# Down blocks finished by token rows, and the last four weight units by a table of plain and split quarters

**Profiler page.** One profiled execution on the slowest core, in us unless ns is written; L12 is line 12 of the kernel. 1 busy time (PEld: TensorE's weight loads), 2 busy tenths in 40 slices (PEclk: granted clock), 3 DMA queues, 4 the chain that ended last, 5 costly groups with the idle time before them and its releaser, 6 DMA issues.

```text
span 876.3 us, 8868 instructions; the slowest of 8 cores (857.4 to 876.3 us)
## 1 busy us (share of the span) xinstructions
PE 779.3 (89%) x3412; PEld 619.4 (71%) x3412; DVE 692.7 (79%) x530; ACT 593.9 (68%) x512; POOL 63.9 (7%) x62
## 2 busy tenths in 40 slices
PE   8999999999998999999997798888788878777776
PEld 6788888877777888887775576666667667555554
DVE  4995767789988653798984979988999787777874
ACT  5845675669866563787764777777787667666662
POOL 3630001000000000000220510000000000000000
PEclk9888888899999999999998999999999997999998
DMA  8974986878999999899999799999999999999994
GB/s 264 328 228 152 306 286 240 266 251 266 335 320 308 325 312 331 278 343 343 339 331 359 243 340 346 349 323 346 340 348 327 348 342 344 328 346 343 343 329 152
DMA packets 42090, 270.52 MB, mean 309 GB/s; under 512 B 4928, under 2 KB 5696, under 8 KB 10560
## 3 DMA queue, kind: packets, MB, share of 16 engines
q1 hardware_dynamic: 41760, 269.90, 92.0%
q10 hardware_dynamic: 288, 0.06, 0.0%
HBM read 269.42 MB, written 0.52 MB: 308 GB/s over the span
## 4 chain that ended last, share of the span: by engine, by line
PE 42%; DVE 25%; DMA 22%; ACT 6%; issue 4%; SPq 1%; ACTq 0%; DVEq 0%
DMA raw<-w_stream 22%; DVE w_lo L935 21%; PE light_ps L1346 8%; PE light_ps L1347 7%; ACT w_hi L677 5%; PE heavy_ps L1245 3%; PE heavy_ps L1243 3%; PE heavy_ps L1244 3%; PE heavy_ps L1266 2%; PE heavy_ps L1267 2%; PE heavy_ps L1268 2%; PE heavy_ps L1257 1%; PE heavy_ps L1259 1%; PE heavy_ps L1258 1%; PE heavy_ps L1283 1%
## 5 line engine op out<-in xcount | busy, mean ns | idle before, releaser
L935 DVE TENSOR_TENSOR w_lo<-raw,w_hi 128x2048 fp32r<-128x2048 f32 (+1 forms) x265 | 562.5, 2156 | 132.5 <-ACT w_hi L677 131.7
L677 ACT ACTIVATE w_hi<-raw 128x2048 fp32r<-128x2048 f32 (+1 forms) x265 | 468.2, 1793 | 144.0 <-PE light_ps L1347 68.8
L1346 PE MATMUL light_ps<-w_hi,act 128*128 128x512 f32 x416 | 175.1, 421 | 40.2 <-DVE w_lo L935 35.7
L1347 PE MATMUL light_ps<-w_lo,act 128*128 128x512 f32 x416 | 168.0, 404 | 0.0
L1346 PEld LDWEIGHTS light_ps<-w_hi,act 128*128 128x128 f32 x416 | 81.3, 195 | 72.0 <-DVE w_lo L935 56.2
L1346 PE MATMUL light_ps<-w_hi,hidden 128*128 128x512 f32 x172 | 72.2, 420 | 28.9 <-DVE w_lo L935 28.6
L1347 PEld LDWEIGHTS light_ps<-w_lo,act 128*128 128x128 f32 x416 | 81.5, 196 | 15.6
L1346 PE MATMUL light_ps<-w_hi,h 128*128 128x512 f32 x192 | 81.2, 423 | 0.3 <-DVE w_lo L935 0.3
L1347 PE MATMUL light_ps<-w_lo,h 128*128 128x512 f32 x192 | 78.9, 411 | 0.0
L1347 PE MATMUL light_ps<-w_lo,hidden 128*128 128x512 f32 x172 | 68.4, 398 | 0.0
L1346 PEld LDWEIGHTS light_ps<-w_hi,hidden 128*128 128x128 f32 x172 | 32.8, 191 | 47.9 <-DVE w_lo L935 41.7
(11 more groups left out here) (213 smaller groups left out, 1001.7 us busy)
## 6 DMA issues: line engine op xcount, KB each, us to landing
raw<-w_stream SPq DMA_DIRECT2D x241, 1024.0 KB, 16.3
raw<-w_stream SPq DMA_DIRECT2D x28, 256.0 KB, 13.1
raw<-x_t SPq DMA_DIRECT2D x3, 1024.0 KB, 13.2
raw<-mem_rows SPq DMA_DIRECT2D x2, 1024.0 KB, 8.9
raw<-mem_t SPq DMA_DIRECT2D x4, 512.0 KB, 12.5
raw<-x_t SPq DMA_DIRECT2D x4, 256.0 KB, 7.2
x<-x_own SPq DMA_DIRECT2D x1, 512.0 KB, 12.6
out_t<-t SPq DMA_DIRECT2D x4, 128.0 KB, 1.9
```

What stands on the lines that cost most here:

```text
L677: return nc.scalar.activation(dst, src, ACT.Copy, **kw)
L935: return nc.vector.tensor_tensor(dst, a, b, op)
L1346: mm(dst, tokens, hi, start=k == 0, stop=False)
L1347: last = mm(dst, tokens, lo, start=False, stop=k == end)
```

**Starting point.**

| | us |
|---|---|
| time, median of 3 runs (lowest to highest) | 880.2 (869.27 to 885.47) |
| profiled execution, span of the slowest core (core 2) | 876.3 |
| spans of the 8 cores in it | 857.4 to 876.3 |
| PE busy (3412 matmuls) | 779.3 (89%) |
| DVE busy | 692.7 (79%) |
| ACT busy | 593.9 (68%) |
| weights and inputs read | 269.42 MB, 308 GB/s |

**Reference program.**

```python
x = x + (gates[:, :, 0] * y_a + gates[:, :, 1] * y_b) @ w_out    # two attention branches, gated
x = x + memory_cross_attention(rmsnorm(x, norm_cross_g), mem_n, w_xq, w_xkv, w_xo)
g, u = jnp.split(rmsnorm(x, norm_ffn_g) @ w_gu, 2, axis=-1)
x = x + (silu(g) * u) @ w_down
return rmsnorm(x, final_norm_g)      # x * rsqrt(mean(x * x) + 1e-6) * gain
```

**Change tried.** The results of a Down block are no longer turned. TensorE adds the residual into the high rows of the block's PSUM bank by four f32 matmuls with the identity behind the block's first unit; ScalarE copies the low rows (64 x 512) to SBUF, and VectorE adds them to the high rows ("merge"). ScalarE squares each row with a running sum, so that the root is one number per token row. The final gains are spread over rows by a matmul of ones with a diagonal matrix that GpSimd makes, and GpSimd multiplies them in. The last block does copy, merge, square and gain in two halves, and the output is stored as rows, one of the four stores from ScalarE's queue. Of the 16 quarters of the last four units, ten are plain and six split, in the order of a table. The diff is cut of declarations and of the host's side.

```diff
@@ -118,11 +118,20 @@
+FIRST_TAIL = UNITS - 4
+TAIL = [(0, 0, True), (0, 1, True), (0, 2, True), (0, 3, True),
+        (1, 0, False), (1, 1, False), (1, 2, False), (2, 0, True), (1, 3, False),
+        (2, 1, True), (2, 3, True), (2, 2, False),
+        (3, 1, True), (3, 0, False), (3, 2, True), (3, 3, True)]
+TAIL_SPLIT = sorted((n, b) for n, b, plain in TAIL if not plain)
+assert len(TAIL) == 16 and len(set(part[:2] for part in TAIL)) == 16
+TAIL_LAST = [max(at for at, part in enumerate(TAIL) if part[0] == n) for n in range(4)]
+assert TAIL_LAST == sorted(TAIL_LAST)
+
+
 
 SLOTS, LATE_SLOTS = 4, 0
 HI_AHEAD = 0
...
@@ -259,11 +268,17 @@
 for i, (kind, n) in enumerate(BLOCKS):
     e = end_of(kind, n)
     gap = 3 if i < NUMBER["branch_a", 0] else 1 if kind == "x_out" else 2
-    if (kind, n) in (("x_q", 0), ("down", 3)):
+    if (kind, n) == ("x_q", 0):
         gap = 0
     elif n == 3 and kind in ("branch_b", "out", "x_out"):
         gap = 1
     stage(e, "copy", i)
+    if kind == "down":
+        stage(end_of("ffn_up", FB - 1) + 3 * n + 3, "gains", n)
+        stage(e, "merge" if n < NB - 1 else "end", n)
+        if n < NB - 1:
+            stage(e + 1, "squares", n)
+        continue
     stage(e + gap, "turn", i)
     if kind in ("branch_b", "out", "x_out"):
...
@@ -280,9 +295,6 @@
 stage(TURN["mem", 7], "x_kv_out", 1)
 stage(TURN["mem", 7], "x_values")
 stage(end_of("x_out", 3) + 3, "norm", 1)
-for n in range(NB - 1):
-    stage(end_of("down", n) + 5, "sums", n)
-stage(end_of("down", 3), "norm", 2)
 
 
...
@@ -505,6 +525,14 @@
             for b in BANKS[name, n]:
                 eng.wait_ge(drained[b], EMPTIED[name, n][b] + 1)
 
+
+        def final_rows(n):
+
+            return (t, x)[n // 2][0:T, :, :].rearrange("p k t -> p (k t)")[:, BW * (n % 2):BW * (n % 2 + 1)]
+
+        def low_rows(n):
+
+            return light_ps[T:2 * T, NUMBER["down", n] % 2, :], y[NUMBER["down", n] % 2][0:T, :]
 
         def diagonal(n):
...
@@ -583,9 +611,9 @@
                 if (kind, i) == ("unit", OWN_BEHIND):
                     sp_.wait_ge(unit_done, TURN["v", 6] + 1)
                     sp_.dma_start(x[:], xOwn).then_inc(own_in, 16)
-            for n in range(NB):
-                sp_.wait_ge(out_ready, n + 1)
-                sp_.dma_start(out[:, NB * n:NB * (n + 1), :], t[:, NB * n:NB * (n + 1), :]).then_inc(stored, 16)
+            for n in range(1, NB):
+                sp_.wait_ge(out_ready, n)
+                sp_.dma_start(out[:, n, :], final_rows(n) if n < NB - 1 else gain_rows[:, n, :]).then_inc(stored, 16)
             sp_.wait_ge(stored, 16 * NB)
 
...
@@ -648,21 +676,37 @@
 
                         pool.wait_ge(swa_max, 2)
                         nc.gpsimd.tensor_tensor(pr[:], pr[:], over_keys(stat_a[:, 3, :]), ALU.mult).then_inc(swa_ready, 1)
+                    elif name == "gains":
+
+                        if i == 0:
+                            pool.wait_ge(x_turned, 4)
+                        else:
+                            pool.wait_ge(gains_done, i)
+                        nc.gpsimd.tensor_tensor(
+                            gain_diag, over_tiles(ident[:], NB),
+                            par[:, G_FINAL + NB * i:G_FINAL + NB * (i + 1)].unsqueeze(2).broadcast_to([P, NB, P]),
+                            ALU.mult).then_inc(diag_ready, 1)
+                    elif name == "squares":
+
+                        pool.wait_ge(row_squared, i + 1)
+                        drained_by(pool, "gains", i)
+                        nc.gpsimd.tensor_tensor(final_rows(i), final_rows(i), gain_rows[:, i, :], ALU.mult)\
+                            .then_inc(weighted, 1)
+                    elif name == "end":
+
+                        drained_by(pool, "gains", i)
+                        for c in range(2):
+                            cols = slice(c * BW // 2, (c + 1) * BW // 2)
+                            pool.wait_ge(merged, i + c + 1)
+                            nc.gpsimd.tensor_tensor(gain_rows[:, i, cols], final_rows(i)[:, cols], gain_rows[:, i, cols],
+                                                    ALU.mult).then_inc(weighted, 1)
                     if name != "turn":
                         continue
                     kind, n = BLOCKS[i]
-                    tiles_ = slice(NB * n, NB * n + NB)
                     if kind in ("out", "x_out"):
 
                         drained_by(pool, "turn", i)
                         add_squares(kind, n)
-                    elif kind == "down":
-
-                        drained_by(pool, "turn", i)
-                        pool.wait_ge(tiles_squared, n + 1)
-                        pool.wait_ge(act_lo, TO_END)
-                        nc.gpsimd.tensor_tensor(t[:, tiles_, :], x[:, tiles_, :], over_tokens(G_FINAL + NB * n, NB),
-                                                ALU.mult).then_inc(gained, 1)
 
         @block.scalar
...
@@ -771,11 +815,32 @@
                 elif name == "norm":
 
                     ac.wait_ge(stat_done, 2 + n)
-                    dst = (rstd_rows[0], rstd_rows[1], rstd_own)[n]
-                    src = bank_of("norm", n)[:, 0:2] if n < 2 else heavy_ps[:, 0, 0:T]
-                    sqrt(dst[:], src).then_inc(drained[BANKS["norm", n][0]], 1)
-                    if n < 2:
-                        nc.scalar.preload_act_table_set(("natural_log_exp_and_others", "sigmoid_and_others")[n])
+                    sqrt(rstd_rows[n][:], bank_of("norm", n)[:, 0:2]).then_inc(drained[BANKS["norm", n][0]], 1)
+                    nc.scalar.preload_act_table_set(("natural_log_exp_and_others", "sigmoid_and_others")[n])
+                elif name == "gains":
+                    ac.wait_ge(unit_done, end_of("ffn_up", FB - 1) + 1)
+                    ac.wait_ge(gains_done, n + 1)
+                    copy(gain_rows[:, n, :], bank_of("gains", n)[0:T, :]).then_inc(drained[BANKS["gains", n][0]], 1)
+                elif name == "squares":
+
+                    ac.wait_ge(merged, n + 1)
+                    nc.scalar.activation(low_rows(n)[1], final_rows(n), ACT.Square, accum_out=row_sums[:, n:n + 1])\
+                        .then_inc(row_squared, 1)
+                elif name == "end":
+                    for c in range(2):
+                        cols = slice(c * BW // 2, (c + 1) * BW // 2)
+                        ac.wait_ge(merged, n + c + 1)
+                        last = nc.scalar.activation(low_rows(n)[1][:, cols], final_rows(n)[:, cols], ACT.Square,
+                                                    accum_out=row_sums[:, n + c:n + c + 1])
+                        last.then_inc(row_squared, 1)
+                    ac.wait_ge(row_squared, NB + 1)
+                    ac.wait_ge(base_ready, 1)
+                    nc.scalar.activation(row_rstd[:], row_sums[:, NB:NB + 1], ACT.Sqrt, bias=row_base[:, 1:2], scale=1.0 / D)\
+                        .then_inc(rooted, 1)
+                    ac.wait_ge(weighted, 1)
+                    ac.wait_ge(rstd_out, 1)
+                    link(copy(final_rows(0), final_rows(0), scale=row_rstd[:, 0:1]))
+                    ac.dma_start(out[:, 0, :], final_rows(0)).then_inc(stored, 16)
                 elif name == "x_kv_out":
                     ac.wait_ge(rstd_ready, 2)
...
@@ -807,10 +872,18 @@
             def copy_block(i):
 
                 kind, n = BLOCKS[i]
-                if i >= 2:
+                if kind == "down" and n >= 2:
+                    ac.wait_ge(merged, n - 1)
+                elif i >= 2:
                     ac.wait_ge(turned, i - 1)
                 ac.wait_ge(unit_done, end_of(kind, n) + 1)
-                if kind == "kv_a":
+                if kind == "down":
+                    src, dst = low_rows(n)
+                    pieces = 1 if n < NB - 1 else 2
+                    for c in range(pieces):
+                        cols = slice(c * BW // pieces, (c + 1) * BW // pieces)
+                        copy(dst[:, cols], src[:, cols]).then_inc(copied, 1)
+                elif kind == "kv_a":
                     ac.wait_ge(rstd_ready, 1)
                     copy(kv_a[:], light_ps[:, i % 2, :], scale=rstd_col[:, 0, 0:1]).then_inc(copied, 1)
...
@@ -892,12 +965,15 @@
                 while done < len(ON_ACT) and ON_ACT[done][0] <= i:
                     do_stage(*ON_ACT[done][1])
                     done += 1
-                if STREAM[i] == LAST:
-                    continue
-
                 if AFTER_TURN[i] >= 0:
                     ac.wait_ge(unit_done, AFTER_TURN[i] + 1)
-                if i in IN_PARTS:
+                if i >= FIRST_TAIL:
+                    for n_, b in TAIL_SPLIT:
+                        if n_ == i - FIRST_TAIL:
+                            cols = slice(BW * b, BW * (b + 1))
+                            ac.wait_ge(part_in[IN_PARTS.index(i)][b], 16)
+                            copy(w_hi[SLOT[i]][:, cols], src[:, cols]).then_inc(tail_hi, 1)
+                elif i in IN_PARTS:
                     for b in range(NB):
```

(155 more changed lines are left out.)

**Predicted.** The weight stream was taken to bound the last blocks and TensorE the very end; 2.0 us more there and 3.3 us less in the finish gave about 1.3 us less, 878 us, range 868 to 885.

**Effect.** New time over old: 1.015, so slower.

| | before | changed |
|---|---|---|
| median of 6 runs, us | 874.87 | 885.11 |
| all six, us | 869.27, 869.40, 869.54, 880.20, 885.47, 920.28 | 880.42, 882.61, 884.99, 885.23, 887.54, 887.91 |
| profiled execution, span, us | 876.3 (core 2) | 880.8 (core 0) |
| PE busy, us (matmuls) | 779.3 (3412) | 780.9 (3388) |
| DVE, ACT, POOL busy, us | 692.7, 593.9, 63.9 | 688.0, 596.4, 77.0 |

The ratio is 1.015, with a 95% interval of 1.0118 to 1.0182: slower, by 13 us. It compares the fast runs of each kernel alone (by their times 882.61 us at the median beside 869.40), and the medians of all six differ by 10 us. Both rows of times scatter by far more than the change's own terms because in some executions one or more pairs of cores is granted a lower TensorE clock.

What follows compares the result with a forecast made beforehand.

Steps and rivals of the forecast that it cites:

- the work at the blocks' ends is hidden by the weight stream: First three Down blocks: added matmuls, gain rows, merges and squares cost no time, as the weight stream bounds there.
- The forecast's way to a slower kernel: Block-end work delays raw-buffer release; stream pauses some 5 us at each of four blocks: 900 us; slower by over 2%: 0.03.
- the table costs TensorE 2.0 us: Last four units: six more plain quarters at 0.40 us add 2.4 us; less small waits, TensorE ends some 2.0 us later.
- the finish gives back 3.3 us: After the last matmul: copy to first scaling takes 2.6 us in place of 5.9, so 3.3 us less.
- the other scalings and the stores remain: End of the kernel: scalings after the first and the output stores stay as before; no time was entered for them.
- the sum of -1.3 us: Whole kernel: 2.0 us more for TensorE's end and 3.3 less in the finish, about 1.3 us or 0.15% less.
- smaller than the spread of the runs before: Whole kernel: the gain of about 1.3 us is less than the earlier runs' scatter, 869 to 885 us.

Runs made afterwards that it cites:

- the first comparison: Changed kernel against the kernel before, six runs each: medians 885.11 and 874.87 us, ratio 1.015.
- the session after it: First chip: changed kernel again, finish by rows alone, and table alone on the kernel before; medians 904.17, 878.52 and 888.63 us, kernel before 882.00.

**Why the prediction was wrong.**

The forecast was 878 us, 1.3 us less than before, with a range of 868 to 885; measured were 885.1 us, and a ratio of 1.015 (1.0118 to 1.0182).

**Main cause.** The 13 us are not spent by the changed instructions. They are the granted clock of one or more pairs of neighbouring cores, and in the traces of the first comparison the time is lost in the first 190 us, where both programs are the same. In the profiled execution of the changed kernel cores 0 and 1 had a clock of 0.81 from 20 to 160 us and got through 480 matmuls from 40 to 160 us, where core 4 at 0.99 got through 542. They first wrote `hidden` (the operand of the Down blocks) at 528.4 and 527.3 us, the six other cores at 511.5 us in the mean, when only one changed instruction, GpSimd's first diagonal of gains, had run, and long after the slow stretch. They ended at 880.8 and 875.1 us and set the time; the others ended at 860.6 to 866.7. The kernel before has such pairs too: its cores 2 and 3 came to the same point at 528.7 and 528.1 us, its other six at 510.2. All six runs of the changed kernel in the first comparison fell at 880 us or more, and in each the core that ended last had a mean clock of 0.910 to 0.936; three of six runs of the kernel before fell at 869. When the changed program was run again beside the kernel before, an execution without a slowed pair took 870.8 us, and the cores with a mean clock of 0.955 or more ended at 863.2 us in the mean with either kernel. On two further chips, where all cores of every profiled execution were slowed alike in the first 200 us, it took 905.6 us beside 904.6, and 902.3 beside 900.3, which is 0.1 and 0.2%.

**What stays open.** Whether the changed kernel meets such pairs more often than the kernel before, or drew more of them by chance. In the first comparison and the session after it, the programs with the table of plain quarters had 2 of 17 times under 873 us, those without it 8 of 17; the changed program's second median was even 2.5% above the kernel before beside it (904.2 and 882.0 us). In that session 14 of 44 pairs were slowed in the programs with the table and 9 of 44 in those without. On a third chip, whose executions also fall into a lower and an upper group, those with the table were in the lower one in 3 of 13, those without in 3 of 17. The counts are too small to decide. No mechanism was seen by which the last 12 us of a program would change the clock of its first 190.

**That the work at the blocks' ends is hidden by the weight stream: nearly right.** The DMA share stays at 1.00 from 820 to 840 us, as before. With the old order of quarters and only the blocks finished by rows, the time from the last write of `hidden` to the last weight matmul was 121.8 us on undisturbed cores beside 120.7 before, and 120.0 beside 120.5 on another chip: from 0.5 less to 1.1 more. There is a new wait, though, that the forecast named in no term. In the changed kernel (core 6 of its profiled execution; start, us, engine, line, what, and in brackets the idle time before and what ended it) the matmul that spreads the gains stops TensorE for 8.3 us, and on cores 0, 2 and 4 for 7.8 to 9.1:

```profile
759.34 2.75 POOL L693 TENSOR_TENSOR t<-t,gain_rows 64x512 f32<-64x512 f32 x1 [16.97 <-ACT y L827]
762.05 1.03 POOL L685 TENSOR_TENSOR mask<-ident,par 128x512 f32<-128x512 f32 x1
763.23 1.94 PE L1528 MATMUL after_ps<-mask,ones 128*64 128x512 f32 x2 [8.28 <-POOL mask L685]
765.27 0.59 ACT L721 ACTIVATE gain_rows<-after_ps 64x512 f32<-64x512 f32 x1 [6.00 <-PE after_ps L1528]
767.69 2.29 DVE L1011 TENSOR_TENSOR w_lo<-raw,w_hi 128x2048 fp32r<-128x2048 f32 x1 [6.72 <-ACT w_hi L721]
```

GpSimd waits for the squares, multiplies for 2.75 us, and only then makes the diagonal that TensorE's next matmul needs; ScalarE waits 6.0 us behind that and VectorE 6.7. TensorE then also runs at a clock of 0.50, its level of 1.2 GHz, for 4.6 us (the columns are the window in us and its length, busy time of TensorE, weight loads, VectorE, ScalarE and GpSimd, then clock, DMA share, GB/s):

```profile
763.20:767.80 4.60, 4.57 (x8) 2.44 (x9) 0.11 (x1) 2.39 (x2) 0.00 (x0) 0.50 1.00 340
```

The buffers ahead of the stream take most of it up: core 6 moved 334, 338 and 341 GB/s in the three stretches of 30 us from 730 us on (338, 345 and 343 before). The forecast's way to a slower kernel, pauses of the stream of 5 us at each block, didn't come.

**That the table costs TensorE 2.0 us: right at full clock, too small at a lower one.** The sixteen quarters took 11.37 us on core 0 in place of 9.3 on core 2 before, 2.06 more, and plain and split quarters kept their 0.86 and 0.46 us. The kernel before with the table alone had 2.1 us more up to its last matmul on undisturbed cores, and these cores ended 2.8 us later (866.0 and 863.2 us in the mean). At a granted clock of 0.81 a plain quarter took 1.05 us and a split one 0.52, and the table cost 3.1 us (13.8 in place of 10.7). Over the whole time from the last write of `hidden` to the last weight matmul, the programs with the table took 1.1 to 3.2 us more than the same ones without it on two chips, and 4.7 on the one where all eight cores were at 0.81 in the table and only half of them without it. Where these numbers differ from the table's own 2.1 to 3.1 us, the difference lies ahead of the last sixteen quarters and stays unexplained.

**That the finish gives back 3.3 us: over-sized.** It gives back 2.2 (9.8 us to 7.6 in the mean of undisturbed cores). The way to the first scaled output was nearly as estimated, 2.95 us in place of 5.9. The forecast then took it that "the other scalings and the stores remain"; they grew, from 3.7 us (872.58 to 876.3) to 4.6 (876.22 to 880.8). It is the stores: VectorE's last scaling ends 1.0 us behind the first one before and 0.8 us behind it after, but a store of 128 KB took 2.4 to 3.0 us from its issue to its landing as 64 rows, and 1.9 to 2.0 as 128 rows before:

```profile
out_t<-t SPq DMA_DIRECT2D x1, 128.0 KB, 2.4
out_t<-t ACTq DMA_DIRECT2D x1, 128.0 KB, 2.7
...
out_t<-gain_rows SPq DMA_DIRECT2D x1, 128.0 KB, 3.0
```

And of the kernel before (the last number is again the median us from issue to landing):

```profile
out_t<-t SPq DMA_DIRECT2D x4, 128.0 KB, 1.9
```

**The step that failed** is the last: that the sum of -1.3 us, "smaller than the spread of the runs before", would leave the time within 868 to 885 and near 878. Two things were wrong in it. The sum's own terms come out at +2.1 and -2.2 with 0 to 1 us for the blocks' ends: from no change to 0.1% more, and no gain; the finish is the term that was mis-sized. And the spread was taken for noise around one level, when it was two or more levels, each set by which cores were slowed: the profiled execution of the kernel before was itself set by a slowed pair, as its list of cores showed (876.3 and 873.8 us at a mean clock of 0.939 and 0.948, beside 857 to 864 us at 0.960 to 0.980). A median of six over such levels moves by 1.5% when the draw is uneven, and no term of the forecast stood for it. The range ended at 885 because the slowest of three runs of the kernel before did; its next three went up to 920.

**What to carry to other kernels.**

List the cores with their clocks first, and ask which of them sets the time and where it lost its time: here two cores of eight did, in a stretch that the change doesn't touch. A change worth 1 or 2 us of 870 can't be read from medians of six when a slowed pair costs 16 to 18; it can be read from stretches of the trace, on cores of like clock. And in the last microseconds, where TensorE is the one that is busy, a quarter that saves the other engines two passes by costing TensorE 0.40 us more is a loss (2.1 us for six such quarters, and 3.1 us at a clock of 0.81). When stores end the kernel, their shape belongs in the sum: here they took back 1 us of what the shorter chain ahead of them gave.

**What the runs showed of the hardware.**

- Granted clock of 0.81, between TensorE's two levels of 1.2 and 2.4 GHz. It begins between 10 and 30 us, after TensorE has been at work for 7.2 to 7.6 us of the first 10, and ends at 160 to 190 us while TensorE stays busy all the time (20.00 of 20 us). In the profiled executions it came to one pair of neighbouring cores or to none in the first comparison and on the first chip, and to all eight on two others, with the same program.
- Later in the program the chips differ too: the second chip granted a mean clock of 0.825 to 0.871 to the changed kernel over the whole span, the first 0.956 to 0.975, and the medians of the kernel before were 904.6 and 882.0 us.
- From a clock of 1.00 to 0.81 a plain f32 quarter grew from 0.86 to 1.05 us (22%), one split into two matmuls from 0.456 to 0.524 us (15%).
- Behind a wait of 8.3 us TensorE ran at a clock of 0.50 for 4.6 us.
- GpSimd's multiplication of 64 x 512 took 2.75 us in the stream, where a subtraction of VectorE ran across it, and 1.40 us in two halves in the finish, where no subtraction did. The kernel before has one of 128 x 256 at the end of each block: it took 0.61 or 0.62 us in 18 cases and 2.54 to 2.60 us in 14, and the 14 are those in which it shared 2.06 us or more with VectorE's subtraction; the 18 shared 0.59 us at most.
- A store of 128 KB to DRAM took 1.9 to 2.0 us from issue to landing from 128 partitions of 1 KB and 2.4 to 3.0 us from 64 partitions of 2 KB; the latter were issued from two queues.
